# Stick-breaking attention by products of keep factors over head pairs, with differenced values and outputs by channel

**Profiler page.** How to read it: one execution, slowest core, us unless ns; L and a number is a source line. 1 busy time by engine, 2 the same in 40 slices (tenths; PEclk the granted TensorE clock), 3 DMA queues, 4 the chain that set the end, 5 groups by cost and what they waited for, 6 DMA issues and landing times.

```text
span 1159.6 us, 17258 instructions; the slowest of 8 cores (1151.1 to 1159.6 us)
## 1 busy us (share of the span) xinstructions
PE 1056.3 (91%) x6947; PEld 918.8 (79%) x6947; DVE 655.9 (57%) x1218; ACT 401.7 (35%) x753; POOL 226.1 (19%) x346
## 2 busy tenths in 40 slices
PE   1799999999999879998889998899999599999997
PEld 1278999789997878876768877398889477999997
DVE  1744312355522779987666462699979942136431
ACT  3253322434523689887433241300000234010001
POOL 1000000000002499900060000038883000000000
PEclk9899999999999999999879999799999888999999
DMA  9734222133231000000190029053038400799940
GB/s 270 257 146 162 92 76 99 64 109 110 84 92 42 1 1 2 1 1 1 37 293 1 1 80 344 17 167 124 1 118 281 160 1 1 248 293 332 334 160 19
DMA packets 23789, 133.94 MB, mean 116 GB/s; under 512 B 4032, under 2 KB 4880, under 8 KB 18464
## 3 DMA queue, kind: packets, MB, share of 16 engines
q1 hardware_dynamic: 23200, 132.32, 34.0%
q10 hardware_dynamic: 288, 0.54, 0.2%
q0 software_dynamic: 224, 0.01, 0.1%
HBM read 131.80 MB, written 0.52 MB: 114 GB/s over the span
## 4 chain that ended last, share of the span: by engine, by line
PE 29%; DVE 12%; DMA 6%; issue 1%; POOL 1%; ACT 1%; POOLq 0%; SPq 0%; DVEq 0%; ACTq 0%
PE ps L1723 7%; PE ps L1541 7%; DVE relu_dots L2217 4%; PE ps L1955 3%; DMA weight_ring<-in_up 3%; PE ps L1858 3%; DMA own_rope_tables<-in_own_rope 2%; DVE conv_T L2288 2%; PE ps L1929 2%; DVE conv_sums L2288 2%; PE ps L1825 1%; PE ps L1736 1%; POOL w_out_low L117 1%; DMA w_out<-in_w_out 1%; PE ps L1890 1%
## 5 line engine op out<-in xcount | busy, mean ns | idle before, releaser
L549 DVE TENSOR_TENSOR w_in_low<-w_in_ring,w_in_high 128x1024 fp32r<-128x1024 f32 (+2 forms) x52 | 61.2, 1186 | 155.8 <-ACT w_in_high L438 155.3
L359 PE MATMUL ps<-w_in_high,h_split 128*128 128x256 f32 x672 | 146.1, 285 | 0.0
L359 PEld LDWEIGHTS ps<-w_in_high,h_split 128*128 128x128 f32 x672 | 114.3, 194 | 0.1
L1723 PE MATMUL ps<-own_h_T,weight_ring 128*128 128x130 f32 (+1 forms) x704 | 89.7, 291 | 4.2 <-DVE own_h_T L2136 4.2
L1723 PEld LDWEIGHTS ps<-own_h_T,weight_ring 128*128 128x128 f32 x704 | 88.6, 197 | 5.3 <-DVE own_h_T L2136 4.5
L364 PE MATMUL ps<-h_split,w_in_high 128*128 128x512 f32 (+2 forms) x288 | 82.5, 394 | 1.6 <-DVE h_split L542 1.6
L438 ACT CAST w_in_high<-w_in_ring 128x1024 fp32r<-128x1024 f32 (+2 forms) x52 | 52.8, 1019 | 80.0 <-DMA w_in_ring<-in_w_in 79.6
L1723 PE MATMUL ps<-h_T,weight_ring 128*128 128x130 f32 x640 | 72.7, 275 | 5.7 <-DMA weight_ring<-in_up 5.7
L1723 PEld LDWEIGHTS ps<-h_T,weight_ring 128*128 128x128 f32 x640 | 72.0, 190 | 6.4 <-issue 6.4
L364 PEld LDWEIGHTS ps<-h_split,w_in_high 128*128 128x128 f32 (+2 forms) x288 | 52.1, 181 | 16.2 <-issue 1.8
L359 PE MATMUL ps<-w_in_low,h_split 128*128 128x256 f32 x224 | 64.0, 286 | 0.0
(11 more groups left out here) (433 smaller groups left out, 2363.8 us busy)
## 6 DMA issues: line engine op xcount, KB each, us to landing
weight_ring<-in_win SPq DMA_DIRECT2D x12, 2048.0 KB, 9.5
w_in_ring<-in_w_in SPq DMA_DIRECT2D x44, 512.0 KB, 4.3
weight_ring<-in_up SPq DMA_DIRECT2D x11, 2048.0 KB, 14.2
down_side<-in_down SPq DMA_DIRECT2D x10, 704.0 KB, 15.3
w_mod_shift_scale<-in_w_mod SPq DMA_DIRECT2D x3, 2048.0 KB, 26.3
weight_ring<-in_down SPq DMA_DIRECT2D x3, 1408.0 KB, 9.0
w_mod_gate<-in_w_mod SPq DMA_DIRECT2D x4, 1024.0 KB, 7.3
w_out<-in_w_out SPq DMA_DIRECT2D x2, 2048.0 KB, 14.0
```

The costliest lines, as they stand in the source:

```text
L359: mm = nc.tensor.matmul(ps[:, b + i // 2, WIDE * (i % 2):WIDE * (i % 2 + 1)], h[:, k, P * i:P * (i + 1)], w, start=start, stop=stop)
L549: nc.vector.tensor_tensor(w_tile(w_parts_in[1], v, k0, k1), w_tile(w_ring, v, k0, k1), w_tile(w_parts_in[0], v, k0, k1).bitcast(F32), ALU. ...
L1723: mm = nc.tensor.matmul(ps[:, b + j // 2, width * (j % 2):width * (j % 2 + 1)], w[:, k, P * j:P * (j + 1)], x[:, k, first:first + width], ...
```

**Timings so far.**

| | us |
|---|---|
| time, median of 3 runs | 1161.26 |
| the profiled execution: its own time | 1161.91 |
| its span on the slowest core | 1159.6 |
| spans of the 8 cores | 1151.1 to 1159.6 |
| PE / PEld busy | 1056.3 (91%) / 918.8 (79%) |
| DVE / ACT / POOL busy | 655.9 (57%) / 401.7 (35%) / 226.1 (19%) |

**Computes.**

```python
def stickbreak_branch(q, k, v):          # 4 heads of 64, 8 blocks of 128 queries, 1024 keys
    z = einsum('bhqd,bhsd->bhqs', qb, kh) * (S_DH ** -0.5)
    strict = kpos[None, :] < tpos[:, None]
    log_keep = where(strict, log_sigmoid(-z), 0.0)
    suffix = cumsum(log_keep, reverse=True) - log_keep
    a = where(strict, exp(log_sigmoid(z) + suffix), 0.0)
    return einsum('bhqs,bhsd->bhqd', a, vh)

# hybrid_layer: three branches, gated, joined, projected
y_m = mlstm_branch(...) * silu(mz)       # 384 channels
y_a = swa_branch(aq, ak, av, a_sinks) * silu(az)   # 6 heads of 64, window 128: 384 channels
y_s = stickbreak_branch(sq, sk, sv) * silu(sz)     # 256 channels
y = concatenate([y_m, y_a, y_s]) @ w_out

# second block, index scores: 8 heads of 64
dots = einsum("bqhd,bsd->bqhs", qib, k_idx_f) * (IDX_DIM ** -0.5)
score = einsum("bqh,bqhs->bqs", wb * (N_IDX_HEADS ** -0.5), relu(dots))
```

**Modification.** Stick-breaking is written as products: with keep = 1 - sigmoid(z) = 0.5 - 0.5 tanh(z/2) and the product p of the keep factors from a key to the end, a weight is the difference of two neighbouring products, and the sum over keys becomes a sum of p times the difference of neighbouring value rows, plus the last value row. Two heads are taken at once, on row halves 0-63 and 64-127 of TensorE for the scores and on column halves for the outputs, which come out by channel; the gates of this branch are made by channel too. Steps in the attention stage become 16 head pairs, the first 12 with two pairs of window heads. Window scores and index scores use row halves instead of padded queries.

```diff
@@ projection: which columns are made how @@
-            "mv", "mv av", "sv", "gate", "gate", "gate", "gate",
+            "mv", "mv av", "sv", "gate", "gate", "gate", [("sz", 0, P), ("sz", 1, P)],
+                    elif chunks[c][0][0] == "sz":
+                        for g in range(2):
+                            ins = nc.scalar.activation(gT_s[:, g, rows], ps[:, b + g, :], ACT.Silu)
+                        ins.then_inc(unit_free[v % 4], 1)
@@ recurrent stage: value differences and last value rows @@
+                sp.dma_start(dv[1:P, :, :], avsv[0:P - 1, :, P:P + SW]).then_inc(dv_in, 16)
+                sp.dma_start(dv[0:1, 1:TT, :], avsv[P - 1:P, 0:TT - 1, P:P + SW]).then_inc(dv_in, 16)
+                for j in range(2):
+                    for c in range(TT):
+                        mm = nc.tensor.matmul(ps[:, 7, MH * VA + TT * j + c:MH * VA + TT * j + c + 1],
+                                              avsv[:, c, P * (j + 1):P * (j + 2)], ident[:, P - 1:P], start=True, stop=True)
+                mm.then_inc(end_full, 1)
-                    for p in range(2 * c, min(2 * c + 2, SH_ + AH)):
-                        h = p % SH_ if p < SH_ else p - SH_
-                        q = (sq if p < SH_ else aq)[:, h // 2, 0:P]
-                        nc.gpsimd.tensor_scalar(first_pads[p], q, half[:, h % 2:h % 2 + 1], None, ALU.mult).then_inc(padded, 1)
+                    if c < TT // 2:
+                        if c == 0:
+                            pool.wait_ge(dv_in, 32)
+                            pool.wait_ge(dv_ready, 1)
+                        two = slice(2 * c, 2 * c + 2)
+                        nc.gpsimd.tensor_tensor(dv[:, two, :], dv[:, two, :], avsv[:, two, P:P + SW], ALU.subtract).then_inc(dv_ready, 1)
@@ attention stage, POOL @@
-                def pad_queries(n):
-                    rows = slice(P * n, P * (n + 1))
-                    for pads, q in ((sq_pad, sq), (aq_pad, aq)):
-                        for h, pad in enumerate(pads):
-                            e = h % 2
-                            nc.gpsimd.tensor_scalar(pad[:, rows], q[:, h // 2, rows], half[:, e:e + 1], None,
-                                                    ALU.mult).then_inc(padded, 1)
-
-                def cell_scale():
-                    pool.wait_ge(hn_in, 16)
+                def own_mask(u):
+
+                    own = keep[:, u % 2, :, P * (u // 2):P * (u // 2 + 1)]
+                    pool.wait_ge(st_keep, u + 1)
+                    nc.gpsimd.affine_select(own, own, [[0, 2], [-1, P]], ALU.is_gt, 1.0, 0, 1).then_inc(st_mask, 1)
...
+                for i in range(NP):
+                    own_mask(i)
+                    if i == 2:
+                        cell_rms()
+                    if 2 <= i < TT + 2:
+                        cell_result(i - 2)
@@ attention stage, TensorE @@
                 def stick_scores(u):
-                    n, h = u // SH_, u % SH_
-                    pe.wait_ge(padded, PADS * n + SH_)
-                    if u >= 2:
-                        pe.wait_ge(st_log, u - 1)
-                    q = sq_pad[h][:, P * n:P * (n + 1)] if n else first_pads[h]
-                    for c in range(0, P * n, 512):
-                        w = min(512, P * n - c)
-                        nc.tensor.matmul(ps[:, 2 * (u % 2) + c // 512, 0:w], q, sk[:, h // 2, c:c + w], start=True, stop=True)
-
-
-                    own_keys = ps[:, 2 * (u % 2) + n // 4, P * (n % 4):P * (n % 4 + 1)]
-                    nc.tensor.matmul(own_keys, q, sk[:, h // 2, P * n:P * (n + 1)], start=True, stop=False)
-                    nc.tensor.matmul(own_keys, ident, nstrict, start=False, stop=True).then_inc(st_z, 1)
+                    n, p = u // 2, u % 2
+                    for g, c, w in score_chunks(u):
+                        scores_read("stick", g)
+                        for e in range(2):
+                            rows = slice(64 * e, 64 * e + 64)
+                            nc.tensor.matmul(scores_of("stick", g)[:, e, 0:w], sq[rows, p, P * n:P * (n + 1)], sk[rows, p, c:c + w],
+                                             start=True, stop=True).then_inc(st_z, 1)
...
                 def stick_outputs(u):
-                    n, h = u // SH_, u % SH_
-                    pe.wait_ge(st_copied, parts_before(u + 1))
+                    n, p = u // 2, u % 2
+                    pe.wait_ge(turn_free, last_turn(u))
                     if u:
-                        pe.wait_ge(swa_out, min(u, NM))
-                    if h == 0 and n:
-                        pe.wait_ge(st_out, n)
+                        pe.wait_ge(st_out, u)
                     for s in range(n + 1):
-                        mm = nc.tensor.matmul(ps[:, 7, SD * h:SD * (h + 1)], sb_T[:, u % 2, s, :],
-                                              avsv[:, s, P + SD * h:P + SD * (h + 1)], start=(s == 0), stop=(s == n))
-                    mm.then_inc(st_pv, 1)
-
...
+                        for e in range(2):
+                            mm = nc.tensor.matmul(ps[64 * e:64 * e + 64, 7, 0:P],
+                                                  dv[:, s, SD * (2 * p + e):SD * (2 * p + e + 1)],
+                                                  prod_T[:, u % 2, e * (n + 1) + s, :], start=(s == 0), stop=(s == n))
+                            if s == n:
+                                mm.then_inc(st_pv, 1)
+
+                for i in range(NP + 3):
+                    if i < NP:
+                        stick_scores(i)
+                    pair = swa_pair(i)
+                    if pair:
+                        swa_scores(pair[0])
+                    if 2 <= i < NP + 2:
+                        stick_transposes(i - 2)
+                    for m in swa_pair(i - 1):
+                        swa_transposes(m)
+                    for m in swa_pair(i - 2):
+                        swa_outputs(m)
+                    if pair:
+                        swa_scores(pair[1])
                     if i >= 3:
                         stick_outputs(i - 3)
@@ attention stage, ScalarE @@
+                def tanhs(u):
+                    for g, c, w in score_chunks(u):
+                        act.wait_ge(st_z, 2 * (g + 1))
+                        if u >= 2 and c == 0:
+                            act.wait_ge(st_scan, 2 * (u - 1))
+                        nc.scalar.activation(keep[:, u % 2, :, c:c + w], scores_of("stick", g)[:, :, 0:w], ACT.Tanh,
+                                             scale=0.5).then_inc(st_tanh, 1)
+
+                def keeps(u):
+                    g, c, w = score_chunks(u)[-1]
+                    act.wait_ge(st_tanh, g + 1)
+                    x = keep[:, u % 2, :, 0:c + w]
+                    nc.scalar.activation(x, x, ACT.Identity, scale=-0.5, bias=half_col).then_inc(st_keep, 1)
+
+                def copy_products(u):
+                    for g, (b0, b1) in enumerate(stick_groups(u)):
+                        t = turn_of["stick", u, g]
+                        act.wait_ge(turn_full, t + 1)
+                        if u >= 2 and g == 0:
+                            act.wait_ge(st_pv, 2 * (u - 1))
+                        nc.scalar.copy(prod_T[:, u % 2, b0:b1, :].rearrange("p s q -> p (s q)"),
+                                       ps[:, 4 + t % 2, 0:P * (b1 - b0)]).then_inc(turn_free, 1)
...
-                def sizes(u):
-                    z, w = scores(u)
-                    e = sb_a[:, u % 2, 0:w]
-                    act.wait_ge(st_z, u + 1)
-                    if u >= 2:
-                        act.wait_ge(st_log, u - 1)
-                    nc.scalar.activation(e, z, ACT.Abs).then_inc(e_act, 1)
-
-                def log_terms(u):
-                    e = sb_a[:, u % 2, 0:scores(u)[1]]
-                    act.wait_ge(e_act, k.up())
-                    nc.scalar.activation(e, e, ACT.Exp, scale=-1.0).then_inc(e_act, 1)
-                    act.wait_ge(e_act, k.up())
-                    nc.scalar.activation(e, e, ACT.Ln, bias=one_col).then_inc(st_ln, 1)
-
-                def weights(u):
-                    w = scores(u)[1]
-                    act.wait_ge(st_log, u + 1)
-                    nc.scalar.activation(sb_b[u % 3][:, 0:w], sb_b[u % 3][:, 0:w], ACT.Exp).then_inc(st_exp, 1)
...
+                nc.scalar.preload_act_table_set("exp_and_others")
+                for i in range(NP + 2):
+                    if i < NP:
+                        tanhs(i)
+                    if 2 <= i:
+                        copy_products(i - 2)
+                    if i < NP:
+                        keeps(i)
+                    for m in swa_pair(i - 1):
+                        copy_probs(m)
+                    if i < 2:
+                        late_squares(TT - 2 + i)
+                    for m in swa_pair(i):
+                        swa_exps(m)
@@ attention stage, VectorE @@
+                def stick_result(u):
+                    n, p = u // 2, u % 2
+                    dve.wait_ge(st_pv, 2 * (u + 1))
```

(116 more changed lines are left out.)

233 lines of the change are left out of this document (92 added, 141 removed).

**Outcome.** Slower: a run takes 0.73% more time than it did.

The changed kernel takes 1169.98 us (median of 20 runs), the kernel before 1161.28 us (median of 20); the ratio is 1.0073, with a 95% interval of 1.0055 to 1.0090. It is a little slower, by less than 1%. The profiled execution took 1167.9 us, its span on the slowest core is 1166.1 us. (At times one die of this chip runs slower than the other, whatever the kernel; the ratios leave such runs out, medians and ranges hold them.)

What follows compares the result with a forecast made beforehand. It took the attention stage, some 169 us with TensorE, VectorE and ScalarE nearly full, as the bound around the change. Terms -32 + 4 - 3 = -31 us gave 1130 us, between 1108 and 1152 in 8 cases of 10.

Steps and rivals of the forecast that it cites:

- the recurrent stage gets about 4 us longer: Recurrent stage, outside the attention stage: sixteen one-column products fetching the last value rows lengthen it by about 4 us.
- the attention stage gets 32 us shorter: Attention stage, some 169 us: sixteen head-pair steps with longer fill and drain make about 137 us, 32 us less.
- nothing is gained after the attention stage: After the attention stage: no gain, since the second half of the output weights lands some 18 us after its end.
- the index scores gain 3 us: Index scores, 16.2 us of products for eight heads: become bound by VectorE's 1.28 us sum, 3 us less.
- if the halves do not overlap: Attention stage rival: TensorE keeps its load, each pair's chain shows, kernel about 1168 us; chance of within 2% 0.30.

**Why the prediction was wrong.**

The main cause of the outcome is a transfer that the prediction never priced. To have each value row beside its neighbour, the change copies 127 rows of SBUF one partition down, 1016 KB, at the head of the recurrent stage's queue. It ran on one of 16 DMA engines at 23 GB/s (a DMA share of 0.07), and the queue's next issue took 41.2 us; the loads behind it came that late, GpSimd waited for them, and the recurrent stage took 87.6 us instead of 43.6. With the same rows moved as 112 and 15 rows the stage took 52.6 us, and with the slow copy put behind the other loads (and GpSimd's subtractions in the next stage) 53.1 us. The copy alone, added to the kernel before, made the stage 82.7 us and the kernel 1202.3 us.

- That the recurrent stage gets about 4 us longer, for sixteen one-column products. This is the step that failed: it got 44 us longer. The list of additions stopped at TensorE and left out the two transfers that the diff puts at the head of the queue, a term of about 35 us (87.6 against 52.6). The named term was too small as well: with the copy repaired, the stage is still 9 us longer than before. The products themselves take 5.9 us. During them and in the 7 us behind them the granted clock is 0.60 and 0.61, where it was 1.00 before, so that the next batch of query products takes 6.4 us instead of 3.6. The two losses overlap: 39 us for the copy alone and 9 us for the rest, 44 us together. The clock did not fall because of the copy, for with the copy alone it stayed at 1.00. Nor did the idle time ahead of the stage bring it down by itself, 1.58 us in the changed kernel and 1.52 us in the kernel before. What is new in that stretch is the one-column products, but no kernel leaves them out, so that they are the cause is likely and not shown.
- That the attention stage gets 32 us shorter, from 169 to 137, because TensorE, VectorE and ScalarE are all relieved. This held: 168.1 to 133.3 us on the median core, and 136.3 to 137.0 us with the value rows moved in two transfers. The work that was to go did go: TensorE 40 us less busy where 45 were expected, VectorE 50 (about 45), ScalarE 42 (about 40). The levels were set too high, as a stretch of 50 us in which all three were nearly full was taken for the whole stage: TensorE was busy for 149.9 us there, not 170. Score products on row halves run side by side, 0.54 us for 512 columns instead of 1.08. Output products on column halves take 0.134 us instead of 0.280, in part perhaps because their weight loads are half as wide (15.4 us of them instead of 38.1).
- That nothing is gained after the attention stage, because the second half of the output weights lands 18 us after its end whatever the transposes take. The reason does not hold, and that nothing was gained was luck. Already in the kernel before, the first output product came 18.0 us after the stage's end on seven of eight cores, on one of them before that half was even taken up, and VectorE's splitting of the transposed tiles filled the time. In the changed kernel 4 us were lost there, 18.0 to 21.7 us: VectorE's subtractions for the branch that now lies in SBUF by channel last 2.45 us each while GpSimd works on the output weights, and 0.43 us when all are made before that. The stretch then takes 19.4 us; the last 1.4 us are not explained. The Trainium skill, "SBUF — State Buffer", section "SBUF: two separate sides", describes a port pair that VectorE with two SBUF inputs and a GpSimd instruction that reads SBUF lock against each other for a whole instruction. The durations agree: 2.45 us against GpSimd's own 2.43.
- That the index scores gain 3 us and become bound by the weighted sum on VectorE. They gained 2.4 us, 22.1 to 19.7; with head-by-head scores put back they took 22.1 us again. With the row halves six of VectorE's sums follow each other with hardly a gap, one each 1.37 us.
- That, if the halves do not overlap, the kernel takes 1168 us. The time came out there, 1169.98 us, and for another reason, as the halves do overlap. A rival that gives the right number shows nothing about its mechanism.

The changes of the stages, as medians over the cores, add up to -2.2 + 44.0 - 34.8 + 3.7 - 0.9 - 2.4 = 7.4 us, against 6.0 us between the two profiled executions. The stretches between and behind these stages are not in the sum, and it compares medians with slowest cores, so the agreement is rough. The 2 us at the start lie within the spread of the cores (354.0 to 361.6 us over both kernels) and are not explained.

**What to carry to other kernels.**

Price every transfer that a change adds, and by its shape: rows that do not divide over the engines, here 127, can run on one of them, and a queue passes that delay to everything issued behind it. Look at what stands behind a new transfer in its queue and who waits for that, even where its own data is needed much later. When a change moves operands from PSUM to SBUF, see which other engine reads SBUF at that moment.

**What the runs showed of the hardware.**

- A copy within SBUF from 127 partitions to 127, in pieces of 1 KB, ran at 23 GB/s with a DMA share of 0.07; with 112 rows in one transfer and 15 in another, the issues of the whole queue took 0.4 to 2 us each. The slow copy held back the issue of the next transfer by 41 to 47 us.
- Float32 products of 512 columns on row halves ran side by side at the full gain, a factor of 2.0. Output products on column halves took 0.134 us with 128 columns instead of 0.280 us with 64, with weight loads of 64 columns instead of 128.
- One-column products are not nearly free: 32 records took 5.9 us, 0.18 us each, at a granted clock of 0.60. The weight loads beside them are as long, 5.74 us of 5.75 in the changed kernel. With 128 weight columns and at a mean clock of 0.96, 288 loads of the attention stage took 38.1 us, so 32 of them would have taken 4.2 us (an estimate from that row).
- A VectorE subtraction with both inputs in SBUF took 0.43 us alone and 2.45 us beside GpSimd instructions of 2.43 us; one that reads PSUM took 0.69 us in both cases.
- In the first 13 us of the recurrent stage the granted clock was 1.00 on all cores of the kernel with only the slow copy added, and 0.60 to 0.73 on those of the changed kernel, which has the one-column products as well.
